# Two conditioning units of layer 0 moved into the projections, one between the branch weights, and two stages in another order

### What does this kernel compute?

```python
c_act = jax.nn.silu(c)
for layer in range(DEPTH):
    ada = c_act @ ada_w[layer] + ada_b[layer]              # 1024 -> 6 x 1024
    sh1, sc1, gt1, sh2, sc2, gt2 = jnp.split(ada, 6, axis=-1)
    h = modulate(rmsnorm(x, norm_mix_w[layer]), sh1, sc1)
    x = x + gt1[:, None, :] * token_mixer(h, ...)          # projections, two branches, gates, mix
    h = modulate(rmsnorm(x, norm_ffn_w[layer]), sh2, sc2)
    f = swiglu(h, ...) if layer % 2 == 0 else moe_swiglu(h, ...)
    x = x + gt2[:, None, :] * f
return rmsnorm(x, final_norm_w)
```

### What was edited?

Layer 0's list of units is changed in three places. Two conditioning units now lie behind projections 2 and 4 (one in each place), so all that follow come two units earlier; none is left behind the eighth gate; the last of the twelve, which lay between the mix units, now lies between wb 0 and wb 1. Their number, and which of them end with a fold, is the same. ACT's casts up to wb 0 are written ahead of its two copies of the recurrence's output (both layers). In the first stage DVE takes the first half of quarter 2 before it copies the turned parameters to `cols`. The final operations multiply by the inverse root and the final weight in one instruction at the end, where before the product with the weight was made half by half.

```diff
     def mixer_units(l):
         for j in range(0 if l else 1, 6):
             units.append((("qkvz", l, j), True))
+            if l == 0 and j in (2, 4):
+                ada_units(l, 1)
...
         for j in range(8):
             units.append((("gate", l, j), True))
-            ada_units(l, ((1, 1, 1, 1, 1, 1, 1, 2), (1, 0, 1, 0, 1, 0, 1, 0))[l][j])
+            ada_units(l, ((1, 1, 1, 1, 1, 1, 1, 0), (1, 0, 1, 0, 1, 0, 1, 0))[l][j])
         for cc in range(2):
             units.append((("wb", l, cc), True))
+            if l == 0 and cc == 0:
+                ada_units(l, 1)
...
                 units.append((("mix", l, cc, kh), True))
-                if l == 0 and (kh, cc) == (0, 1):
-                    ada_units(l, 1)
...
+                ahead(("wb", l, 0), 0)
                 for n in range(TB):
                     act.wait_ge(o_ps, TB * l + n + 1)
...
                 act.activation(o_sq, OT, ACT.Square).then_inc(osq_s, 1)
-                ahead(("wb", l, 0), 0)
...
             take_upto(u_of[("ada", 0, 1, 0)])
             norm(0, m_xn)
+            take_upto(u_of[("ada", 0, 2, 0)])
             dve.wait_ge(prm_t, 2)
             dve.tensor_copy(cols[:], ps[2][:, 0:2 * P]).then_inc(cols_s, 1)
...
                     dve.tensor_tensor(xs[:, tb, cs], xs[:, tb, cs], ps[2 * hf + tb][:], ALU.add).then_inc(xf_s, 1)
-                    dve.wait_ge(xf_s, 2 * hf + tb + 1)
-                    ins = dve.tensor_tensor(e_acc[:, tb, cs], xs[:, tb, cs], fw_row[:, cs], ALU.mult)
-                    if hf == 0 and tb == 1:
-                        dve.wait_ge(sq3_s, 2)
-                        dve.tensor_scalar(stat[:, 12:14], stat[:, 6:8], 1.0 / D, EPS, ALU.mult,
-                                          ALU.add).then_inc(b3_s, 1)
-            link(ins)
+            dve.wait_ge(sq3_s, 2)
+            dve.tensor_scalar(stat[:, 12:14], stat[:, 6:8], 1.0 / D, EPS, ALU.mult, ALU.add).then_inc(b3_s, 1)
+            dve.wait_ge(xf_s, 2 * TB)
...
-                dve.tensor_scalar(e_acc[:, tb, :], e_acc[:, tb, :], stat[:, 4 + tb:5 + tb], None,
-                                  ALU.mult).then_inc(out_s, 1)
+                dve.scalar_tensor_tensor(e_acc[:, tb, :], xs[:, tb, :], stat[:, 4 + tb:5 + tb], fw_row[:],
+                                         ALU.mult, ALU.mult).then_inc(out_s, 1)
```

### Where does the old version spend its time?

How to read it: one execution, slowest core, us unless ns; L and a number is a source line. 1 busy time by engine, 2 the same in 40 slices (tenths; PEclk the granted TensorE clock), 3 DMA queues, 4 the chain that set the end, 5 groups by cost and what they waited for, 6 DMA issues and landing times.

```text
span 1702.0 us, 26902 instructions
## 1 busy us (share of the span) xinstructions
PE 1658.3 (97%) x10362; PEld 1441.7 (85%) x10362; DVE 1471.5 (86%) x1479; ACT 1083.5 (64%) x947; POOL 73.1 (4%) x132
## 2 busy tenths in 40 slices
PE   6999999999999999999999999999999999999997
PEld 6978899999999799987888888888888888888875
DVE  6979789998877786789998899899989989989998
ACT  4565455434355754576777777777777777777775
POOL 5010000000000100000010000000000000100000
PEclk8999999999999999999999999999999999999999
DMA  9746767898945274689999999999999999999994
GB/s 308 255 159 208 222 215 248 305 327 306 321 141 185 75 201 167 216 308 341 346 391 378 364 397 361 379 394 359 383 387 363 386 384 361 387 381 360 399 392 158
DMA packets 261449, 519.99 MB, mean 306 GB/s; under 512 B 12170, under 2 KB 75892, under 8 KB 261364
## 3 DMA queue, kind: packets, MB, share of 16 engines
q1 hardware_dynamic: 257988, 506.21, 83.6%
q0 software_dynamic: 3376, 12.58, 1.9%
HBM read 510.90 MB, written 7.86 MB: 305 GB/s over the span
## 4 chain that ended last, share of the span: by engine, by line
PE 81%; DVE 13%; issue 2%; ACT 2%; DMA 1%; POOL 0%; DVEq 0%; SPq 0%; ACTq 0%; POOLq 0%
PE bank L1158 17%; PE bank L1160 17%; PE bank L1159 17%; PE bank L1164 4%; PE bank L1265 4%; PE bank L1271 4%; PE bank L1267 4%; PE bank L1166 4%; PE bank L1165 4%; DVE w_lo L1880 2%; DVE ada_acc L1898 2%; DVE w_lo L2073 2%; PE bank L1807 1%; ACT w_hi L1080 1%; DMA ring<-in_moe_w_gate_dram 1%
## 5 line engine op out<-in xcount | busy, mean ns | idle before, releaser
L2073 DVE TENSOR_TENSOR w_lo<-ring,w_hi 128x2048 fp32r<-128x2048 f32 x336 | 764.3, 2289 | 84.3 <-ACT w_hi L1080 82.7
L1080 ACT CAST w_hi<-ring 128x2048 fp32r<-128x2048 f32 x336 | 643.2, 1915 | 125.4 <-PE bank L1160 115.3
L1158 PE MATMUL bank<-w_hi,xg_hi 128*128 128x512 f32 x896 | 353.0, 394 | 2.0 <-DVE w_lo L2073 0.9
L1160 PE MATMUL bank<-w_hi,xg_lo 128*128 128x512 f32 x896 | 349.1, 390 | 0.0
L1159 PE MATMUL bank<-w_lo,xg_hi 128*128 128x512 f32 x896 | 348.8, 389 | 0.0
L1880 DVE TENSOR_TENSOR w_lo<-ring,w_hi 128x2048 fp32r<-128x2048 f32 x94 | 214.0, 2288 | 24.7 <-ACT w_hi L787 24.4
L787 ACT CAST w_hi<-ring 128x2048 fp32r<-128x2048 f32 x94 | 179.2, 1910 | 58.8 <-PE bank L1166 55.6
L1158 PEld LDWEIGHTS bank<-w_hi,xg_hi 128*128 128x128 f32 x896 | 168.3, 188 | 40.1 <-issue 3.9
L1160 PEld LDWEIGHTS bank<-w_hi,xg_lo 128*128 128x128 f32 x896 | 168.2, 188 | 35.8
L1159 PEld LDWEIGHTS bank<-w_lo,xg_hi 128*128 128x128 f32 x896 | 168.4, 188 | 33.6
L1158 PE MATMUL bank<-w_hi,h_hi 128*128 128x512 f32 x448 | 179.2, 400 | 0.0
(11 more groups left out here) (457 smaller groups left out, 2356.5 us busy)
## 6 DMA issues: line engine op xcount, KB each, us to landing
ring<-in_moe_w_gate_dram SPq DMA_DIRECT2D x112, 1024.0 KB, 7.4
ring<-in_moe_w_up_dram SPq DMA_DIRECT2D x112, 1024.0 KB, 7.4
ring<-in_moe_w_down_dram SPq DMA_DIRECT2D x112, 1024.0 KB, 7.3
ring<-in_ada_w_dram SPq DMA_DIRECT2D x48, 1024.0 KB, 6.2
ring<-in_w_in_dram SPq DMA_DIRECT2D x38, 1024.0 KB, 5.6
ring<-in_ffn_w_gate_dram SPq DMA_DIRECT2D x14, 1024.0 KB, 5.8
ring<-in_ffn_w_up_dram SPq DMA_DIRECT2D x14, 1024.0 KB, 5.5
ring<-in_ffn_w_down_dram SPq DMA_DIRECT2D x14, 1024.0 KB, 6.0
```

What stands on the lines that cost most here:

```text
L1080: act.copy(w_hi[MOE_BUF[p % NS_MOE]][:], ring[:, p % RING, :]).then_inc(hi_ready, 1)
L1158: pe.matmul(o, xh, wh, start=start, stop=False)
L1160: return pe.matmul(o, xl, wh, start=False, stop=stop)
L2073: dve.tensor_tensor(w_lo[b][:], ring[:, p % RING, :], f32(w_hi[b][:]), ALU.subtract).then_inc(taken, 1)
```

### What were the times without the change?

| | |
|---|---|
| median of 3 runs | 1702.09 us (1700.07 to 1704.11) |
| profiled execution, its time | 1703.84 us |
| its span | 1702.0 us |
| PE busy | 1658.3 us, 97% |
| DVE busy | 1471.5 us, 86% |
| ACT busy | 1083.5 us, 64% |
| transfers | 519.99 MB, mean 306 GB/s |
| PE's granted clock | 0.994 of full speed |

### What did the forecast say?

PE carries 81% of the chain, but DVE, full in the projections, was taken to set the added cost. Terms -1.0 + 5.75 - 0.8 - 0.7 = +3.25 us gave 1705.3 us on the median, range 1701.0 to 1708.5.

### What happened to the run time?

New time over old: 1.0021, so close to no change.

The changed kernel took 1705.55 us in the median of ten runs (1702.68 to 1708.11), the kernel before 1702.40 in ten runs beside it (1700.07 to 1704.11): a ratio of 1.0021, 95% interval 1.0012 to 1.0030, 3.15 us more. The profiled execution took 1707.43 us, with a span of 1705.7 (before 1703.84 and 1702.0). In its chain of waits PE has 79% and DVE 15%, 81% and 13% before.

The account below looks back on a forecast made before the run.

Parts of the forecast that it names:

- three signs that it named for being wrong: No PE wait in projection 5 or swq; granted clock below 1.00 after 45 us; PE waiting again in the gates.
- rival 2: Projections: PE's clock falls in the two new stalls, costing 2.4 us more, 1707.7 us; chance 0.14.
- first stage: Conditioning products fill DVE's 1.60 us wait before cols, limited by weight landings: -1.0 us, ends 0.3 and 1.6 gained.
- units in the projections: Two units, 7.35 us on DVE, exceed its lead; PE stalls twice, starts swq late: +5.75 us, ends 4.5 and 6.2.
- gate 7 and branch weights: PE's 2.76 us wait at wb 0 goes, a 1.7 us stall comes at wb 1: -0.8 us, ends 0 and -2.8.
- mix: A 4.49 us unit leaves, but the next stage hangs on ACT's unmoved cast: 0, ends 0 and -1.0 us.
- final operations: Four products go, two closing passes lengthen to 1.28 us: -0.7 us, ends -0.3 and -1.2.
- The step to the landing of unit (3,1): First stage: at 2.98 us a unit its weights land at 30.06; four products, 3.15 us, end at 33.2.
- the step that left the clock at 1.00 behind these stalls: Projections: swq's first half after the stalls was priced at 24 matmuls of 0.23, 5.6 us.
- The bound named for the store: Program end: if the store needs its time from the first half on, the final operations give -1.2 us.
- Rival 1: The projections hide both units, so nothing is late: -2.5 us, 1699.6 us, not slower; chance 0.14.
- Rival 3: Removed units were never on the path and the first stage waits for transfers: +5.0 us, 1707.1 us; chance 0.04.

Follow-up runs that it names:

- e8_early_warm: e7_early with five more warming matmuls ahead of the first stage's last conditioning sum; 1698.38 us, ratio 0.9972 to the kernel before.
- e3_filled: Changed kernel with warming matmuls on unread data in PE's two stalls, nine in projection 5 and twelve ahead of swq; 1704.93 us, ratio 1.0008 to before.
- e1_first: The kernel before with the first-stage edit alone; 1702.86 us against 1702.77, ratio 0.9998.
- e4_no_units: Changed kernel with the old list of units; first stage, earlier cast and final operations stay changed; 1700.97 us, ratio 0.9993 to before.
- e5_one_unit: Changed kernel with one unit behind projection 2 and the other behind gate 7; 1699.82 us, ratio 0.9983 to before.
- e6_wb_clear: Changed kernel with the unit between wb 0 and wb 1 put back into the mix stage; 1703.32 us, ratio 1.0006 to before.
- e2_units: The kernel before with the new list of units alone; 1709.45 us against 1702.77, ratio 1.0037.
- e7_early: e4_no_units with gate 7's first unit taken in DVE's recurrence wait, its fold split over the next two gaps; 1697.54 us, ratio 0.9969 to before.

### Why was the prediction right, and where it was not?

The forecast, 1705.3, was 0.25 us off, and the two stalls, the wait at wb 1 and the shorter end all came. But one of the three signs that it named for being wrong came too: the granted clock fell below 1.00 after 45 us. That is the mechanism of rival 2, which had a chance of 0.14 and a price of 2.4 us. The sum is right all the same because errors cancel, and that part is luck. Between the means of three profiles of each kernel:

| term | predicted | measured | from |
|---|---|---|---|
| first stage | -1.0 | -1.5 | convolution 46.92 to 45.37 |
| units in the projections | +5.75 | +8.1 | to gb 48.35 to 56.49 |
| from gb to the last value | 0 | 0.0 | 100.65 to 100.63 |
| gate 7 and branch weights | -0.8 | -1.4 | value to oa_lo 20.84 to 19.44 |
| mix | 0 | +0.4 | to f_sq 34.96 to 35.39 |
| from f_sq to the closing adds | 0 | -0.2 | 1438.90 to 1438.67 |
| final operations | -0.7 | -1.25 | 10.99 to 9.74 |
| sum | +3.25 | +4.1 | spans 1701.6 to 1705.7; the medians differ by 3.15 |

The projections cost 2.35 us more than their term; the first stage, gate 7 and the final operations gave 1.7 more than theirs. The profiled executions of the changed kernel (1706.66 to 1708.33) all lie above its median, so the measured column is one of slower executions.

*First stage.* The step to the landing of unit (3,1), estimated at 30.06 from even steps, held in its way: DVE was released by it at 30.14 in the second profile of the changed kernel and ended at 33.26, where the prediction had 33.2; in the first and third it had landed earlier and the products ended at 32.38. Of the nine profiles with this edit (e8_early_warm left out) six end at 32.2 to 32.5 and three, in which DVE waits for that landing, at 33.25 to 33.5; their mean is 32.7, and 33.9 in the four without the edit, 1.2 later. The convolution starts at 45.5 and 46.65, 1.1 earlier, though the clock in the first projection has its part in that (in e3_filled the products end at 32.33 and the convolution starts at 46.39, with a granted clock of 0.50 from 39 to 41). So the term was right as a mean of two cases, and the -1.5 of the table holds some luck. Why the landing differs between executions stays open.

*Projections.* The stalls were predicted at 2.5 and 3.3 and measured at 2.30 and 3.01, and with the clock held (e3_filled) the term is 5.9 against 5.75. What failed is the step that left the clock at 1.00 behind these stalls, on one row, that at 206, behind a single wait. The stalls did drop the clock, in all five profiles of kernels with both units and no filling, for 1.3 to 2.8 us over e3_filled's 54.18; rival 2's price lies within that. The Trainium skill, "TensorE: Matmul & The Clock Gate", section "HAM oscillation — how this bites in real kernels", says that idle gaps between bursts put PE back to half rate; here the granted clock of 0.50 behind two gaps agrees, and the gap of 2.30 us is shorter than the waits of some 3 to 5 us of the case in that section, that of 3.01 at their lower end.

*Gate 7 and the branch weights.* The working, oa_lo at 217.0 from 217.83, was -0.8 where the clock stays at wb 0, and the profiles gave 20.30 - 19.43 = -0.87. What it left out is that the removed wait had a price beyond its length: the clock fell behind it in three of the five profiles that have it as it was (the third of before, e1_first, e4_no_units), 1.3 to 1.6 us each. The wait of 1.90 that took its place can do the same (the third of the changed kernel and e5_one_unit, 36.4 to f_sq and not 34.9), which is the +0.4 of the mix row. e6_wb_clear shows that the unit between wb 0 and wb 1 ate 1.2 us of the gain.

*Mix.* With the clock held nothing changes there (34.96 and 34.90), as predicted.

*From f_sq to the closing adds.* The -0.2 shows nothing: the three profiles of before alone differ by 1.3 us there (1438.15 to 1439.44).

*Final operations.* DVE's end gains 0.81 (predicted 0.7). The store adds 0.4: the span ends 3.1 and not 3.5 us behind the last pass, whose halves now come 1.39 us apart and came 0.86 apart. From its issue to its landing the second half's store took 3.1 us before and takes 2.6 now; the first half's takes 2.7 in both. The bound named for the store, -1.2, was the right value.

Rival 1, that the projections hide both units, is out by e2_units; by e5_one_unit they hide about half of one. Rival 3 is out by the first stage's rows and by e7_early.

Two sums of the prediction don't come out. Rival 1 with the first stage's upper end is 1702.09 - 1.6 - 0.8 - 0.7 = 1699.0, and not 1698. The ends of all terms add up to -2.4 and +5.6, which is 1699.7 to 1707.7; how they were narrowed to 1703.4 to 1707.0 isn't said. Neither touches the 1705.3.

### What carries over to other kernels?

A lead of one engine over another is an account: the first unit laid on DVE in the projections cost 1.6 us and both together 5.9, because the second found the account empty. Moved work belongs in a wait of its own engine that is as long as the work: products of 3.10 us in a wait of 3.21, and the fold in two of 1.26 and 1.25, pushed the recurrence back by no more than 0.1 us, and that version had the lowest median of all. Price a new PE wait in a dense stretch above its length: here a pair of 2.3 and 3.0 us cost another 1.3 to 2.8 us for the clock in five of five profiles, and a single wait of 2.8 another 1.3 to 1.6 in three of five. So profile a kernel more than once before taking a clock of 1.00 behind such a wait for a rule.

### What did the runs show of the hardware?

The same program with the same wait of 2.76 to 2.78 us at wb 0 kept a granted clock of 1.00 behind it in two executions and dropped to 0.50 in a third, with 1.6 us lost. Runs of one kernel spread over some 4 to 6 us (1700.07 to 1704.11 in ten of before, 1700.30 to 1706.55 in 27 others). That spread goes with the clock: of the 53 runs of before beside the experiments, the eleven with a mean granted clock of 0.998 took 1700.30 to 1701.28, and the sixteen with 0.994 or less 1703.47 to 1706.55. Profiles of before with spans of 1699.9 and 1702.9 differ by the clock behind wb 0 for 1.6 of those 3.0 us; another 1.0 lies between f_sq and the closing adds, where the granted clock is 0.59 from 712 to 716 us in the slower and 1.00 in the faster. Matmuls that feed nothing, put into the stalls, held the clock at 1.00 in the one profile of e3_filled; five of them in the first stage did not in that of e8_early_warm. A single wait of 1.90 to 1.91 us at wb 1 dropped the clock in two of five profiles, and the single wait of 1.27 of e5_one_unit did not.
